# A chunked delta-rule recurrence: state and output terms joined into products over 128 rows, decay applied to the sum

## The chip, the cores and the metric

The kernel runs on one core of one Trainium2 chip. The metric is the device time of one execution in microseconds (us), the median of three runs: 835.27 us before the change (833.85 to 835.98).

The core has five engines that work beside each other: TensorE (PE; its weight loads are shown as PEld), VectorE (DVE), ScalarE (ACT), GpSimd (POOL) and SyncE (SP, which issues nearly all transfers here). They wait for each other by semaphores only.

## The reference, cut to what matters

One inference step of a decoder layer: an input projection, a recurrent branch (RWKV-7), a retention branch, a merge, and a mixture of experts, for 528 prompt tokens and 8 sample tokens. The change touches the recurrence over the prompt alone. Per head (8 heads, 64 values by 64 keys) it is

```
def step(S, inp):                       # S: state [value, key]
    r_t, w_t, k_t, v_t, kk_t, a_t = inp
    sa = einsum('bhvk,bhk->bhv', S, -kk_t)
    S = S * w_t + sa[..., None] * (kk_t * a_t) + v_t[..., None] * k_t
    y = einsum('bhvk,bhk->bhv', S, r_t)
    return S, y
```

w_t is a decay per channel, kk_t a normalised key, a_t a gate.

## The kernel before

The 528 tokens are cut into 9 chunks (CHUNKS, line 33): 8 of C = 64 tokens and a last one of 16. Within a chunk the recurrence is solved in matrix form. The 8 heads lie as 4 pairs (NP = 4, index p), the two heads of a pair (index s) on partitions 0 to 63 and 64 to 127. Operands are scaled by running decays: ep is the decay from the chunk's start up to a token, en its inverse. wk_p makes from them ar (scaled -kk and r) and bk (scaled b = kk*a and k).

The steps of chunk c, each a branch of the engines' loops over STEPS:

- wk_e: ACT makes ep and en (lines 1895, 1896). wk_p: DVE makes bk and ar. wk_d (line 2209): DVE multiplies both halves of bk by the decay up to the chunk's end; the result is bkp.
- wk_a: PE makes the products of keys with keys and queries (line 1499: 64 rows by 64 columns by 128, b in bank 2, k in bank 3), small blocks for a triangular solve (1503, 1507), and transposes v and bkp's b part; wk_k transposes the k part (1527). ACT copies the transposed tiles to tok (line 1909, two copies of 64 partitions for each of v, b, k). DVE masks bank 2 to ab (2225) and bank 3 to kq (2235).
- wk_x, wk_t: the triangular solve in levels, 32x32 blocks on PE, a DVE step behind each.
- wk_r (lines 1565, 1569): the right-hand side, ar times state plus kq times v. wk_sa, wk_y, wk_sb: the two halves of the solution sa; ACT copies sa out of PSUM after wk_sa and after wk_sb, one copy of 128x256 each (1921).
- wk_sp (2254): DVE multiplies the state by the chunk's decay, to stp. wk_s: PE makes the state's increment from two products (1608 keys with sa, 1612 keys with v) and the output from three (1618 with the state, 1622 with sa, 1626 with v). DVE adds increment and stp (2259); ACT copies the output to ly (1926).

Each of these PE products is issued for both heads of a pair one behind the other, on the two diagonal quarters of the array, and each product of 32-bit data appears in the trace as two records of LDWEIGHTS and two of MATMUL (two passes).

The order of the work is one list, STEPS, made by order(); every engine walks through the same list and does what of it is its own. Between the recurrence's steps, take(n) puts n parts of other jobs on PE: parts of the projection in a seven-product form (j_f, line 1322), of branch B's projection (j_bb, 1299), later branch A's projection (j_ba, 1677). Their order and number do not depend on times. In iteration c of the loop at line 358 the front of chunk c+1 (wk_a, solve) is laced with the back of chunk c (wk_r to wk_s). Jobs alternate between PSUM banks 0 and 1, which ACT or DVE empties. Behind the last chunk come the group norms (j_mean, j_var, j_bc), j_ba, the output projection j_out, routing and the experts.

On SP the store of the final state (line 1193) waits for the last DVE step of wk_s; the loads of w_out stand behind it. The loads of the experts' weights stand behind a wait for the last j_ba (line 1208).

Of the kernel before, what the change touches and what calls it, by code (L numbers as in the profile page):

```python
# [21 lines left out]
P = 128  # L22
# [170 lines left out]
def order():  # L193
# [85 lines left out]
    then(46, ("wk_e", 0), *prep(0, ("wk_p", 0), ("wk_p", 1), ("wk_p", 2), ("wk_p", 3), ("wk_d", 0), ("wk_d", 1)))  # L279
# [78 lines left out]
    for c in range(-1, len(CHUNKS) - 1):  # L358
# [7 lines left out]
        s += [("wk_t", c + 1, 2), ("wk_k", c + 1)] + sa + ([("wk_sp", c)] if c >= 0 else [])  # L366
# [13 lines left out]
        s += [("wk_t", c + 1, 8)] + prep(c + 2, ("wk_d", 0)) + take(TAKES[6])  # L380
        if 16 in lev:
            s += [("wk_x", c + 1, 16)] + prep(c + 2, ("wk_p", 2)) + take(TAKES[7])
            s += [("wk_t", c + 1, 16)] + prep(c + 2, ("wk_p", 3), ("wk_d", 1)) + take(TAKES[8], 1) + beside(3)
    r, sa, _, _, st = solved(len(CHUNKS) - 1)
    s += r + take(2, 2) + sa + [("wk_sp", len(CHUNKS) - 1)] + take(2, 2) + st
# [56 lines left out]
def hybrid_step(nc, I, O):  # L442

    with ExitStack() as ctx:
# [33 lines left out]
        ab2 = at(NP * 2 * C, NP, 2, C, start=top[0] - 1024)  # L478
        kq2 = at(NP * 2 * C, NP, 2, C, start=top[0] - 512)
# [25 lines left out]
        tok2 = at(3 * NP * C, 3, NP, C, start=top[0] - 2 * T)  # L505
# [12 lines left out]
        bkp = at(2 * NP * C, 2, NP, C)  # L518
        tp = [at(2 * NP * H, 2, NP, H), tp2]
        ab = [at(NP * 2 * C, NP, 2, C), ab2]  # L520
        kq = [at(NP * 2 * C, NP, 2, C), kq2]
        tok = [at(3 * NP * C, 3, NP, C), tok2]
# [3 lines left out]
        sa = at(NP * C, NP, C)  # L526
        st = at(2 * NP * C, 2, NP, C)
        stp = at(NP * C, NP, C)
# [128 lines left out]
        s_abp = sem("s_abp")  # L657
# [14 lines left out]
        s_sp = sem("s_sp")  # L672
# [108 lines left out]

        def wk(c, s):
            t0, w = CHUNKS[c]
            return t0, w, slice(64 * s, 64 * s + 64), slice(64 * s, 64 * s + w)

# [470 lines left out]
        def _(pe):  # L1256
# [98 lines left out]
            for step in STEPS:  # L1355
# [122 lines left out]
                elif kind == "wk_a":  # L1478
# [14 lines left out]
                    for i in range(2):  # L1493
                        for p in range(NP):
                            for s in range(2):
                                _, _, full, part = wk(c, s)
                                o = psum[part, 1024 + 512 * i + 128 * p:1024 + 512 * i + 128 * p + 128]\
# [15 lines left out]
                    for i in range(2):  # L1513
                        b = 7 - i
                        if i == 1:
                            pe.wait_ge(s_abp, 2 * c + 1)
                        for p in range(NP):
                            src = v_f[:, p, t0:t0 + w] if i == 0 else bkp[:, 0, p, 0:w]
                            last = nc.tensor.transpose(bank(b, 512, w)[:, p * P:(p + 1) * P], src, ident)  # L1519
                        last.then_inc(s_px, 1)  # L1520
                elif kind == "wk_k":
# [3 lines left out]
                    pe.wait_ge(s_abp, 2 * c + 2)  # L1525
                    for p in range(NP):
                        last = nc.tensor.transpose(bank(7, 512, w)[:, p * P:(p + 1) * P], bkp[:, 1, p, 0:w], ident)
                    last.then_inc(s_px, 1)
                elif kind == "wk_x":
# [7 lines left out]
                    for p, s, d, g, rd in tiles_of(c):  # L1537
                        last = mm(psum[g, 2304 + H * p:2304 + H * p + n], ab[c % 2][g, p, 0, rd], tp[c % 2][g, 0, p, 0:n],  # L1538
# [15 lines left out]
                elif kind == "wk_r":  # L1554
# [27 lines left out]
                elif kind == "wk_y":  # L1582
# [3 lines left out]
                    for p, s, d, g, rd in tiles_of(c):  # L1586
                        if d == 0:
                            last = mm(psum[64 * s + H:64 * s + 64, 1536 + 64 * p:1536 + 64 * p + 64], ab[c % 2][g, p, 0, H:C],
                                      sa[g, p, :], start=True, stop=True)
# [9 lines left out]
                elif kind == "wk_s":  # L1599
# [5 lines left out]
                    for p in range(NP):  # L1605
                        for s in range(2):
                            _, w, full, part = wk(c, s)
                            mm(psum[full, 3584 + 64 * p:3584 + 64 * p + 64], tok[q][part, 1, p, :], sa[part, p, :],
                               start=True, stop=False)
                        for s in range(2):  # L1610
                            _, w, full, part = wk(c, s)
                            last = mm(psum[full, 3584 + 64 * p:3584 + 64 * p + 64], tok[q][part, 2, p, :],
                                      tok[q][part, 0, p, :], start=False, stop=True)
                    last.then_inc(s_ps, 1)
                    for p in range(NP):
                        for s in range(2):
                            _, w, full, part = wk(c, s)
                            mm(psum[full, 3072 + 64 * p:3072 + 64 * p + w], st[full, q, p, :], ar[full, q, p, 1, 0:w],
                               start=True, stop=False)
                        for s in range(2):  # L1620
                            _, w, full, part = wk(c, s)
# [1266 lines left out]
```

## Time and profile before

| | |
|---|---|
| median of three runs | 835.27 us (833.85 to 835.98) |
| profiled execution | 832.76 us, of which 831.3 us from the first to the last instruction |
| granted TensorE clock | 0.984 of full over the span |
| PE busy | 801.4 us (96%), 8878 matmul records |
| DVE busy | 431.5 us (52%) |
| ACT busy | 208.7 us (25%) |
| POOL busy | 33.2 us (4%) |
| stretch of the recurrence | first product (L1499) at 274.0 us, last (L1626) at 556.8 us |

"L1608" is line 1608 of the kernel. "A*B CxN" behind a matmul is its array block (rows by columns) and what streams through (partitions by columns). A matmul's own duration holds its way through the array, so the time that a product takes from PE is the distance from its start to the next one's. "issue" as a releaser means that the engine waited for nothing that the profile shows.

### The profile page before, as it was taken

To read this page: it belongs to the slowest core of one execution; us is meant where nothing else is said; L and a number is where in the kernel's file an instruction comes from. 1 tells how busy PE (TensorE), PEld (TensorE's weight loads), DVE (VectorE), ACT (ScalarE), POOL (GpSimd) and SP (SyncE) were. 2 spreads that over 40 slices of the span, in tenths; PEclk is the share of its full clock that TensorE was granted. 3 is DMA by queue.
4 is the path that set the end of the run, shared out by engine and by line. 5 is a ranking of instruction groups with operands and counts; after the bars stand their busy time and mean duration, and the time that the engine had idled before them with its cause. 6 is when DMAs were issued, how large, how long until landed. Compare 5 with 4: busy or idle time off the path is not lost.

```text
span 831.3 us, 20637 instructions
## 1 busy us (share of the span) xinstructions
PE 801.4 (96%) x8878; PEld 557.0 (67%) x8878; DVE 431.5 (52%) x856; ACT 208.7 (25%) x488; POOL 33.2 (4%) x31
## 2 busy tenths in 40 slices
PE   7999999999999999999999999999999879999994
PEld 6877777787768777777777877767787733333331
DVE  6765567688758465556565455436414342111125
ACT  3122222255424211221211332220004411111144
POOL 0000000000000000000000000000000011222221
PEclk9999999999999999999999999999999969999997
DMA  9441322322112102102230012037655579999964
GB/s 334 198 131 56 137 92 78 152 102 102 51 50 91 40 31 64 54 16 64 67 110 28 29 52 68 14 120 299 233 207 203 173 284 421 387 391 388 387 223 182
DMA packets 36393, 126.96 MB, mean 153 GB/s; under 512 B 5736, under 2 KB 16008, under 8 KB 31440
## 3 DMA queue, kind: packets, MB, share of 16 engines
q1 hardware_dynamic: 32416, 115.78, 37.1%
q0 software_dynamic: 3888, 9.87, 4.3%
q8 instruction: 71, 1.16, 0.6%
q14 instruction: 18, 0.15, 0.1%
HBM read 106.31 MB, written 18.68 MB: 150 GB/s over the span
## 4 chain that ended last, share of the span: by engine, by line
PE 89%; DMA 4%; DVE 3%; issue 2%; ACT 1%; SPq 0%; POOL 0%; POOLq 0%; DVEq 0%; ACTq 0%
PE psum L1341 21%; PE psum L1322 12%; PE psum L1677 9%; PE psum L2548 9%; PE psum L2580 4%; PE psum L1299 4%; PE psum L1499 2%; PE psum L1286 2%; PE psum L1275 2%; PE psum L1538 2%; PE psum L1633 1%; PE psum L1551 1%; PE psum L2528 1%; PE psum L1361 1%; PE psum L1548 1%
## 5 line engine op out<-in xcount | busy, mean ns | idle before, releaser
L2004 DVE TENSOR_TENSOR arena<-arena 128x512 f32<-128x512 f32 (+10 forms) x312 | 170.5, 546 | 51.1 <-ACT arena L1776 31.4
L1341 PE MATMUL psum<-arena 128*128 128x268 f32 x784 | 189.5, 393 | 0.0
L1341 PEld LDWEIGHTS psum<-arena 128*128 128x128 f32 x784 | 145.1, 189 | 37.8 <-issue 11.6
L1776 ACT ACTIVATE arena<-psum 128x268 f32<-128x268 f32 (+5 forms) x220 | 85.5, 396 | 306.5 <-PE psum L1341 146.7
L2004 DVE TENSOR_TENSOR arena<-psum,arena 128x256 f32<-128x256 f32 (+5 forms) x170 | 71.6, 425 | 89.1 <-PE psum L1551 22.8
L1322 PE MATMUL psum<-arena 128*128 128x268 f32 x392 | 104.9, 402 | 0.0
L1677 PE MATMUL psum<-arena 128*128 128x268 f32 x384 | 91.0, 391 | 1.6 <-DVE arena L2004 1.2
L2548 PE MATMUL psum<-arena 128*32 128x512 f32 (+1 forms) x640 | 86.1, 600 | 0.5 <-DVE arena L2701 0.3
L1322 PEld LDWEIGHTS psum<-arena 128*128 128x128 f32 x392 | 69.8, 189 | 20.3 <-issue 6.3
L1677 PEld LDWEIGHTS psum<-arena 128*128 128x128 f32 x384 | 71.1, 189 | 17.7 <-issue 3.3
L2701 DVE TENSOR_TENSOR arena<-psum,arena 128x256 f32<-128x256 f32 (+2 forms) x38 | 24.3, 663 | 105.5 <-ACT arena L2615 90.8
L1776 ACT ACTIVATE arena<-arena 128x268 f32<-128x268 f32 (+8 forms) x104 | 44.7, 465 | 106.8 <-PE psum L1689 58.8
L2548 PEld LDWEIGHTS psum<-arena 128*32 128x32 f32 (+1 forms) x640 | 25.2, 116 | 57.8 <-issue 57.2
L2007 DVE SCALAR_TENSOR_TENSOR arena<-arena 128x536 f32<-128x536 f32 (+7 forms) x87 | 49.5, 569 | 13.8 <-DMA arena<-arena 6.4
L1057 POOL DMA_INDIRECT arena<-u_rows,ids x12 | 12.4, 1034 | 728.3 <-PEq L2397 669.6
L2580 PE MATMUL psum<-arena 128*32 128x512 f32 (+1 forms) x288 | 40.2, 596 | 0.0
L1909 ACT ACTIVATE arena<-psum 64x256 f32<-64x256 f32 (+1 forms) x54 | 20.4, 377 | 65.4 <-PE psum L1519 47.2
L2007 DVE SCALAR_TENSOR_TENSOR arena<-psum,arena 128x268 f32<-128x268 f32 (+2 forms) x23 | 10.3, 450 | 49.2 <-PE psum L1677 39.6
L1299 PE MATMUL psum<-arena 128*128 128x268 f32 x128 | 34.4, 401 | 0.0
L2007 DVE SCALAR_TENSOR_TENSOR arena<-arena,psum 128x268 f32<-128x268 f32 (+1 forms) x36 | 18.8, 522 | 23.8 <-PE psum L1677 13.8
L1299 PEld LDWEIGHTS psum<-arena 128*128 128x128 f32 x128 | 22.7, 189 | 6.5 <-issue 1.9
L2004 DVE TENSOR_TENSOR arena<-arena,psum 128x268 f32<-128x268 f32 (+2 forms) x31 | 13.1, 422 | 23.5 <-PE psum L1322 19.7
(207 smaller groups left out, 763.7 us busy)
## 6 DMA issues: line engine op xcount, KB each, us to landing
arena<-in_w_gu SPq DMA_DIRECT2D x16, 2048.0 KB, 20.8
arena<-in_w_in SPq DMA_DIRECT2D x46, 512.0 KB, 4.0
arena<-in_w_dn SPq DMA_DIRECT2D x16, 1024.0 KB, 19.7
arena<-in_w_out SPq DMA_DIRECT2D x2, 2048.0 KB, 15.2
arena<-arena SPq DMA_DIRECT2D x5, 536.0 KB, 6.5
arena<-in_x SPq DMA_DIRECT2D x8, 268.0 KB, 5.0
arena<-arena SPq DMA_DIRECT2D x16, 134.0 KB, 4.4
arena<-in_x SPq DMA_DIRECT2D x1, 2144.0 KB, 15.6
```

Of the source, the lines that this page charges most:

```text
L1275: last = mm(ps, wt[:, i, k, :], u[:, k, cols(hf)], start=(k == 0), stop=(k == KD - 1))
L1299: last = mm(ps, bb_tile(m)[:, k, :], ret_o[:, k, cols(hf)], start=(k == 0), stop=(k == NP - 1))
L1322: last = mm(ps, w[:, k // 2, k % 2, :], x[:, k, :], start=(k == 0 and i in (0, 1, 3)), stop=(k == KD // 2 - 1), skip_group_check=i not in ...
L1341: last = mm(ps, w[:, k, :], x[:, k, :], start=(k == 0 and i in (0, 1, 3)), stop=(k == KD // 2 - 1), skip_group_check=i not in (0, 1, 3))
L1677: last = mm(ps, w[:, k, :], x[:, k, cols(hf)], start=(k == 0), stop=(k == nk - 1))
L1776: run(nc.scalar.activation(out, in_, fn, **kw), s)
L1909: nc.scalar.activation(tok[c % 2][part, i, :, :], src, ACT.Copy).then_inc(s_toks if s else s_act, 1)
L2004: run(v.tensor_tensor(out, a, b, op), s)
L2007: run(v.scalar_tensor_tensor(out, a, sc_, b, op0, op1), s)
L2548: last = mm(bank(2 + i % 2)[part], ue[:, i % 2, k, part], w_gu[x % NWE][:, k, :], start=(k == 0), stop=(k == KD - 1))
L2580: last = mm(bank(down_bank(e) + q)[part], hht(e)[:, f, part], w_dn[x % NWE][:, f, 512 * q:512 * q + 512], start=(f == 0), stop=(f == 1))
L2701: v.tensor_tensor(out, x, y, op).then_inc(s, 1)
```

## The change

- The decay to the chunk's end is taken out of the keys. wk_d and bkp go; the transposes take bk itself. wk_sp and stp go: the new state is (increment + old state) times the decay, two DVE steps at wk_s. The decay is a small tile of its own, e_end, made by a third ACT step in wk_e (128x4).
- The transposed b and k of a head go to keys[:, p, s, :], b on one half of the partitions and k on the other; sa and v go to vals[:, p, s, :] in the same places (head 0: b and sa on partitions 0 to 63, k and v on 64 to 127; head 1 the other way). The masked products are ak, laid out alike: line 1499's products for k are written to the other half than before, with head s in bank 2+s.
- With that, keys with sa and keys with v are one product over 128 rows, and so are the outputs' sa and v terms. The right-hand side's v term is taken over 128 rows too, with zeros where sa will stand; POOL writes these zeros (18 memsets), behind wk_s of chunk c-2.
- ACT's copy of sa becomes two, one for each head, in 32 partitions each.

```diff
# order(): the steps wk_d and wk_sp are taken out; everything else keeps its place
# new helper
+        def masked(c, a):
+            w = CHUNKS[c][1]
+            x = psum[:, 1024:2048].rearrange("t (s p a k) -> t p s a k", p=NP, s=2, a=2)[:, :, :, a, 0:w]
+            return ak[c % 2][:, :, :, a, 0:w], x, cc("ai", 2, C)[:, a, 0:w].unsqueeze(1).unsqueeze(1).broadcast_to([P, NP, 2, w])
# GpSimd
+            for c in range(NCH):
+                if c < 2:
+                    job_done(pool, ("j_w", len(PAIRS) - 1, SEVEN - 1))
+                    pool.wait_ge(s_copy, 16 * (4 * RH + 1))
+                else:
+                    pool.wait_ge(s_ps, 2 * c - 2)
+                for s in range(2):
+                    x = half(s, C) if CHUNKS[c][1] == C else slice(0, P)
+                    nc.gpsimd.memset(vals[c % 2][x, :, s, :], 0.0).then_inc(s_zero, 1)
+                pool.wait_ge(s_zero, 2 * c + 2)
# TensorE, wk_a
-                                o = psum[part, 1024 + 512 * i + 128 * p:1024 + 512 * i + 128 * p + 128]\
+                                o = psum[half(abs(s - i), w), 1024 + 512 * s + 128 * p:1024 + 512 * s + 128 * p + 128]\
# TensorE, wk_r
+                    pe.wait_ge(s_zero, 2 * c + 2)
+                    for p in range(NP):
+                        for s in range(2):
+                            _, w, _, part = wk(c, s)
+                            mm(psum[part, 3072 + 64 * p:3072 + 64 * p + 64], ak[q][:, p, s, 0, 0:w], vals[q][:, p, s, :],
+                               start=(p == 0), stop=False, skip_group_check=True)
                     for p in range(NP):
                         for s in range(2):
                             _, w, full, part = wk(c, s)
-                            mm(psum[part, 3072 + 64 * p:3072 + 64 * p + 64], ar[full, q, p, 0, 0:w], st[full, q, p, :],
-                               start=True, stop=False)
-                        for s in range(2):
-                            _, w, full, part = wk(c, s)
-                            last = mm(psum[part, 3072 + 64 * p:3072 + 64 * p + 64], kq[q][part, p, 0, 0:w],
-                                      tok[q][part, 0, p, :], start=False, stop=True)
+                            last = mm(psum[part, 3072 + 64 * p:3072 + 64 * p + 64], ar[full, q, p, 0, 0:w], st[full, q, p, :],
+                                      start=False, stop=True, skip_group_check=True)
# TensorE, wk_s
-                            mm(psum[full, 3584 + 64 * p:3584 + 64 * p + 64], tok[q][part, 1, p, :], sa[part, p, :],
-                               start=True, stop=False)
-                        for s in range(2):
-                            _, w, full, part = wk(c, s)
-                            last = mm(psum[full, 3584 + 64 * p:3584 + 64 * p + 64], tok[q][part, 2, p, :],
-                                      tok[q][part, 0, p, :], start=False, stop=True)
+                            _, _, full, _ = wk(c, s)
+                            last = mm(psum[full, 3584 + 64 * p:3584 + 64 * p + 64], keys[q][:, p, s, :], vals[q][:, p, s, :],
+                                      start=True, stop=True)
                     last.then_inc(s_ps, 1)
                     for p in range(NP):
                         for s in range(2):
-                            _, w, full, part = wk(c, s)
-                            mm(psum[full, 3072 + 64 * p:3072 + 64 * p + w], st[full, q, p, :], ar[full, q, p, 1, 0:w],
-                               start=True, stop=False)
+                            _, w, full, _ = wk(c, s)
+                            mm(psum[full, 3072 + 64 * p:3072 + 64 * p + w], vals[q][:, p, s, :], ak[q][:, p, s, 1, 0:w],
+                               start=(p == 0), stop=False, skip_group_check=True)
+                    for p in range(NP):
                         for s in range(2):
-                            mm(psum[full, 3072 + 64 * p:3072 + 64 * p + w], sa[part, p, :], ab[q][part, p, 1, 0:w],
-                               start=False, stop=False)
-                        for s in range(2):
-                            last = mm(psum[full, 3072 + 64 * p:3072 + 64 * p + w], tok[q][part, 0, p, :],
-                                      kq[q][part, p, 1, 0:w], start=False, stop=True)
+                            _, w, full, _ = wk(c, s)
+                            last = mm(psum[full, 3072 + 64 * p:3072 + 64 * p + w], st[full, q, p, :], ar[full, q, p, 1, 0:w],
+                                      start=False, stop=True, skip_group_check=True)
# ScalarE, wk_e
-                    if c >= 2:
-                        act.wait_ge(s_sp, c - 1)
+                    if c >= 3:
+                        act.wait_ge(s_st, c - 1)
+                    f(e_end[:, c % 3], ly[:, :, t0 + w - 1], ACT.Exp, scale=-DECAY, s=s_e)
# ScalarE, wk_sa and wk_sb
-                    f(sa, psum[:, 3328:3584].rearrange("t (p k) -> t p k", p=NP), s=s_sa)
+                    for s in range(2):
+                        x = slice(64 * s + (0 if kind == "wk_sa" else H), 64 * s + (min(CHUNKS[c][1], H) if kind == "wk_sa" else C))
+                        nc.scalar.activation(vals[c % 2][x, :, s, :], psum[x, 3328:3584].rearrange("t (p k) -> t p k", p=NP),
+                                             ACT.Copy).then_inc(s_sa if s else s_act, 1)
...
# VectorE
-                    tt(bkp[:, i, :, 0:w], bk[:, q, i, :, 0:w], bc(ep[:, q, :, w], w), s=s_abp)
-                    tt(ab[c % 2][:, :, :, 0:w], b2[:, :, :, 0:w], ai, s=s_tri)
+                    tt(*masked(c, 0), s=s_tri)
-                        tt(kq[c % 2][:, :, :, 0:w], bank(3).rearrange("t (p a k) -> t p a k", p=NP, a=2)[:, :, :, 0:w],
-                           pairs(cc("ai", 2, C)[:, :, 0:w]), s=s_tri)
+                        tt(*masked(c, 1), s=s_tri)
-                    tt(stp, st[:, q], bc(ep[:, q, :, CHUNKS[c][1]], C), s=s_sp)
-                    tt(st[:, 1 - q], bank(7, 256).rearrange("t (p k) -> t p k", p=NP), stp, ALU.add, s=s_st)
+                    tt(st[:, 1 - q], bank(7, 256).rearrange("t (p k) -> t p k", p=NP), st[:, q], ALU.add)
+                    tt(st[:, 1 - q], st[:, 1 - q], bc(e_end[:, c % 3], C), s=s_st)
```

## Rows read from the trace of the kernel before

**Rows 1.** The page's parts 1 and 4, whole span: busy time, and the chain that ended last.

```profile
PE 801.4 (96%) x8878; PEld 557.0 (67%) x8878; DVE 431.5 (52%) x856; ACT 208.7 (25%) x488; POOL 33.2 (4%) x31
PE 89%; DMA 4%; DVE 3%; issue 2%; ACT 1%; SPq 0%; POOL 0%; POOLq 0%; DVEq 0%; ACTq 0%
```

**Rows 2.** Windows: us; busy of PE, PEld, DVE, ACT, POOL; clock; DMA share, GB/s.

```profile
305.00:545.00 240.00, 239.37 (x5180) 182.86 (x5179) 129.52 (x274) 54.91 (x145) 0.00 (x0) 1.00 0.16 49
```

**Rows 3.** Waits, 305 to 545 us: who for whom, us in total, times, longest.

```profile
DVE arena L2004 <- PE psum L1322: 23.2, 21, 2.5
...
PEld psum L1538 <- issue: 10.6, 30, 0.4
...
PEld psum L1322 <- DVE arena L2004: 1.1, 3, 0.4
```

**Rows 4.** Timeline of PE, wk_s of chunk 3: start, us, line, block, records merged.

```profile
411.40 0.33 PE L1608 MATMUL psum<-arena 64*64 64x64 f32 x4
411.57 0.28 PE L1612 MATMUL psum<-arena 64*64 64x64 f32 x4
...
412.38 0.28 PE L1618 MATMUL psum<-arena 64*64 64x64 f32 x4
...
413.88 0.72 PE L1299 MATMUL psum<-arena 128*128 128x268 f32 x2
```

**Rows 5.** Timeline of PE, wk_r of chunk 4.

```profile
428.46 0.33 PE L1565 MATMUL psum<-arena 64*64 64x64 f32 x4
428.63 0.28 PE L1569 MATMUL psum<-arena 64*64 64x64 f32 x4
...
429.54 0.70 PE L1633 MATMUL psum<-arena 128*128 128x512 f32 x1
```

**Rows 6.** Timeline of PE, the shape 128*64 (L1662), and plain 128*128 passes.

```profile
561.31 0.39 PE L1677 MATMUL psum<-arena 128*128 128x268 f32 x1
561.63 1.04 PE L1662 MATMUL psum<-arena 128*64 128x244 f32 x8
562.60 0.94 PE L1677 MATMUL psum<-arena 128*128 128x268 f32 x3
...
585.63 4.68 PE L1677 MATMUL psum<-arena 128*128 128x268 f32 x20
```

**Rows 7.** Timeline of PE, wk_r of the last chunk (16 tokens).

```profile
543.10 0.29 PE L1565 MATMUL psum<-arena 64*16 64x64 f32 x4
543.32 0.29 PE L1569 MATMUL psum<-arena 16*16 16x64 f32 x4
...
544.85 0.72 PE L1322 MATMUL psum<-arena 128*128 128x268 f32 x2
```

**Rows 8.** Timeline of PE, wk_s of the last chunk.

```profile
553.65 0.33 PE L1608 MATMUL psum<-arena 16*64 16x64 f32 x4
...
556.97 0.72 PE L1677 MATMUL psum<-arena 128*128 128x268 f32 x2
```

**Rows 9.** Timeline of PE, wk_y of chunk 3 (blocks off the diagonal).

```profile
405.14 0.63 PE L1588 MATMUL psum<-arena 32*32 32x64 f32 x15
```

**Rows 10.** Groups by line and form on ACT, 305 to 545 us: busy us, mean ns.

```profile
L1909 ACT ACTIVATE arena<-psum 64x256 f32<-64x256 f32 x40 | 15.1, 378 | 46.1 <-PE psum L1519 34.4 <-PE psum L1527 11.1
```

**Rows 11.** Timeline of ACT in chunk 3: the copies of sa after wk_sa and wk_sb.

```profile
403.20 0.39 ACT L1776 ACTIVATE arena<-psum 128x256 f32<-128x256 f32 x1
...
408.04 0.39 ACT L1776 ACTIVATE arena<-psum 128x256 f32<-128x256 f32 x1 [3.85 <-PE psum L1596]
```

**Rows 12.** Groups by line and form on DVE, 305 to 545 us.

```profile
L2004 DVE TENSOR_TENSOR arena<-arena 128x256 f32<-128x256 f32 x44 | 18.8, 427 | 1.5
```

**Rows 13.** Timeline of POOL, up to 700 us.

```profile
670.09 1.17 POOL L1057 DMA_INDIRECT arena<-u_rows,ids  x1 [669.65 <-PEq L2397]
```

**Rows 14.** Waits of the DMA queues on SP, 500 to 831 us.

```profile
SPq L692 <- DVE arena L2007: 29.1, 1, 29.1
```

More of the change, by code:

```diff
@@ L278, in order @@
     then(30, ("kkr", 1))
-    then(46, ("wk_e", 0), *prep(0, ("wk_p", 0), ("wk_p", 1), ("wk_p", 2), ("wk_p", 3), ("wk_d", 0), ("wk_d", 1)))
+    then(46, ("wk_e", 0), *prep(0, ("wk_p", 0), ("wk_p", 1), ("wk_p", 2), ("wk_p", 3)))
     for n in range(NRP, len(PAIRS)):
@@ L365, in order @@
         s += [("wk_x", c + 1, 2)] + r + take(TAKES[1], 1)
-        s += [("wk_t", c + 1, 2), ("wk_k", c + 1)] + sa + ([("wk_sp", c)] if c >= 0 else [])
+        s += [("wk_t", c + 1, 2), ("wk_k", c + 1)] + sa
         s += ([("wk_e", c + 2)] if c + 2 < len(CHUNKS) else []) + take(TAKES[2], 1)
@@ L379, in order @@
             side += norms(1)
-        s += [("wk_t", c + 1, 8)] + prep(c + 2, ("wk_d", 0)) + take(TAKES[6])
+        s += [("wk_t", c + 1, 8)] + take(TAKES[6])
         if 16 in lev:
             s += [("wk_x", c + 1, 16)] + prep(c + 2, ("wk_p", 2)) + take(TAKES[7])
-            s += [("wk_t", c + 1, 16)] + prep(c + 2, ("wk_p", 3), ("wk_d", 1)) + take(TAKES[8], 1) + beside(3)
+            s += [("wk_t", c + 1, 16)] + prep(c + 2, ("wk_p", 3)) + take(TAKES[8], 1) + beside(3)
     r, sa, _, _, st = solved(len(CHUNKS) - 1)
-    s += r + take(2, 2) + sa + [("wk_sp", len(CHUNKS) - 1)] + take(2, 2) + st
+    s += r + take(2, 2) + sa + take(2, 2) + st
     side += [("j_mean", 6)] + norms(2)
@@ L477, in hybrid_step @@
         up_g = at(512)
-        ab2 = at(NP * 2 * C, NP, 2, C, start=top[0] - 1024)
-        kq2 = at(NP * 2 * C, NP, 2, C, start=top[0] - 512)
+        ak2 = at(2 * NP * 2 * C, NP, 2, 2, C, start=top[0] - 1024)
         u = at(KD * T, KD, T)
@@ L504, in hybrid_step @@
         gd = at(T)
-        tok2 = at(3 * NP * C, 3, NP, C, start=top[0] - 2 * T)
+        keys2 = at(2 * NP * C, NP, 2, C, start=top[0] - 2 * T)
         tp2 = at(2 * NP * H, 2, NP, H, start=top[0] - 2 * T + 3 * NP * C)
@@ L517, in hybrid_step @@
         bk = at(2 * 2 * NP * C, 2, 2, NP, C)
-        bkp = at(2 * NP * C, 2, NP, C)
+        keys = [at(2 * NP * C, NP, 2, C), keys2]
         tp = [at(2 * NP * H, 2, NP, H), tp2]
-        ab = [at(NP * 2 * C, NP, 2, C), ab2]
-        kq = [at(NP * 2 * C, NP, 2, C), kq2]
-        tok = [at(3 * NP * C, 3, NP, C), tok2]
+        ak = [at(2 * NP * 2 * C, NP, 2, 2, C), ak2]
+        vals0 = at(2 * NP * C, NP, 2, C)
+        e_end = at(3 * NP, 3, NP)
+        top[0] += NP * C - 3 * NP
         xl = at(NP * H, NP, H)
@@ L780, in hybrid_step, with half @@
         LEV0 = [sum(NLEV[:c]) for c in range(NCH)]
+        def half(s, w):
+            return slice(64 * s, 64 * s + w)
         def wk(c, s):
@@ L1587, in _ @@
                         if d == 0:
-                            last = mm(psum[64 * s + H:64 * s + 64, 1536 + 64 * p:1536 + 64 * p + 64], ab[c % 2][g, p, 0, H:C],
-                                      sa[g, p, :], start=True, stop=True)
+                            last = mm(psum[64 * s + H:64 * s + 64, 1536 + 64 * p:1536 + 64 * p + 64], ak[c % 2][g, p, s, 0, H:C],
+                                      vals[c % 2][g, p, s, :], start=True, stop=True)
                     last.then_inc(s_py, 1)
@@ L1902, in _ @@
                         act.wait_ge(s_ps, 2 * c - 2)
+                    if CHUNKS[c][1] < C and kind == "wk_a":
+                        act.wait_ge(s_zero, 2 * c + 2)
                     for i in (0, 1) if kind == "wk_a" else (2,):
@@ L1908, in _ @@
                                 .rearrange("t (p s k) -> t p s k", p=NP, s=2)[:, :, s, :]
-                            nc.scalar.activation(tok[c % 2][part, i, :, :], src, ACT.Copy).then_inc(s_toks if s else s_act, 1)
+                            to = (keys if i else vals)[c % 2][half(s if i == 1 else 1 - s, w), :, s, :]
+                            nc.scalar.activation(to, src, ACT.Copy).then_inc(s_toks if s else s_act, 1)
                             if s == 0:
@@ L2193, in _ @@
                     if i == 0:
-                        dve.wait_ge(s_e, 2 * c + 2)
+                        dve.wait_ge(s_e, 3 * c + 3)
+                    if i == 0 and c >= 2:
+                        dve.wait_ge(s_px, 3 * c - 3)
                     if i == 2 and c >= 2:
@@ L2202, in _ @@
                         tt(ar[:, q, :, 1, 0:w], r_f[:, :, x], ep[:, q, :, 1:w + 1], s=s_ab)
-                elif kind == "wk_d":
-                    _, c, i = step
-                    q = c % 2
-                    _, w, _, _ = wk(c, 0)
-                    if c and i == 0:
-                        dve.wait_ge(s_px, 3 * c)
-                    tt(bkp[:, i, :, 0:w], bk[:, q, i, :, 0:w], bc(ep[:, q, :, w], w), s=s_abp)
                 elif kind == "wk_a":
@@ L2216, in _ @@
                     tpc = tp[c % 2]
-                    b2 = bank(2).rearrange("t (p a k) -> t p a k", p=NP, a=2)
-                    ai = pairs(cc("ai", 2, C)[:, :, 0:w])
                     n = min(w, H)
@@ L2250, in _ @@
                     tt(y1, psum[:, 1536:1792].rearrange("t (p k) -> t p k", p=NP), rr, ALU.add, s=s_y1)
-                elif kind == "wk_sp":
-                    c = step[1]
-                    q = c % 2
-                    tt(stp, st[:, q], bc(ep[:, q, :, CHUNKS[c][1]], C), s=s_sp)
                 elif kind == "wk_s":
```

25 lines of the change are left out of this document (10 added, 15 removed).

## The prediction

> **What bounds the kernel now.** I read the page's busy times and its chain first. PE is busy for 801.4 of 831.3 us, and 89% of the chain that ended last is PE [rows 1]: the reader is to see that an engine other than PE can be made faster without anything ending earlier. Busy time on PE hides gaps, so the stretch of the recurrence comes next: of the 240 us from 305 to 545, PE is busy for 239.37, DVE for 129.52, ACT for 54.91, and the clock is granted in full [rows 2]. Then the waits of that stretch [rows 3]. DVE waits for PE by the tens of us (23.2 us on one line alone). PE's weight loads wait for DVE 1.1 us on the line where it is most, and its five such rows add up to 3.6 us. The waits of PEld for "issue" (10.6 us in 30 cases, at most 0.4) stand where the block's shape changes; they are priced below. So this stretch costs what PE issues, and a product taken away counts in full, whereas work taken from DVE counts for 3.6 us at most.
>
> **What a pair of products costs.** In wk_s of chunk 3 the four groups L1608 and L1612 (8 pairs of heads' products, two passes each) last from 411.40 to 412.38, the twelve pairs of L1618 to L1626 from there to 413.88 [rows 4]. Four records start within 0.117 us, though one of them lasts over 0.2 us, so the two heads' blocks run side by side and a pair costs 0.117 us.
>
> **What a change of shape costs.** Plain passes follow each other in (4.68 - 0.39) / 19 = 0.226 us. Ahead of the 128*64 block the distance is 561.63 - 561.31 = 0.32, that is 0.094 more [rows 6]. The first pass behind a change is also longer: the first L1565 group takes 0.17 us to the next start in place of 0.117 [rows 5]. A change into a block of half width thus costs 0.094 + 0.05 = 0.145 us.
>
> **PE, the 8 full chunks.** wk_s had 20 pairs: 4 x (2 for the state + 3 for the output). It gets 4 x (1 + 2) = 12, which takes away 8 x 0.117 = 0.936 us. Its shape now changes once within, from 128 rows (joined products) to 64 rows (the state's term): + 0.145. wk_r keeps 8 pairs, four of them now over 128 rows, and gains one such change: + 0.145. Net per chunk: 0.936 - 0.290 = 0.646 us, in 8 chunks 5.2 us. I take a 128-row pair of 64 columns at 0.117 like the 64-row pair. No row has this shape at 64 columns. The nearest is L1662 (128*64, 244 columns, eight records): from 561.63 to 562.60 is 0.97 us; less 0.145 for its own change and what follows, some 0.83 for four passes, 0.207 each. Eight passes one behind the other would have taken 1.6 us, so blocks that share all rows and split the columns do run side by side, and the time goes by the columns streamed: 64 columns would take 0.054, the measured 0.058 of the 64-row pass. The bounds are 0.117 (side by side) and 0.234 (one behind the other).
>
> **PE, the last chunk.** With 16 tokens, products of 64 and of 16 rows alternate, and each alternation is a change: wk_r lasts 544.85 - 543.10 = 1.75 us [rows 7], against 429.54 - 428.46 = 1.08 in a full chunk [rows 5]; wk_s lasts 556.97 - 553.65 = 3.32 against 2.48 [rows 8, 4]. After the change one alternation is left in each. wk_r becomes 1.08 + 0.145 = 1.22 (saves 0.53); wk_s 12 x 0.117 + 0.05 + 0.145 + 0.094 = 1.69 (saves 1.63), with the pairs of 16 columns taken at the price of 64, the upper bound. Together 2.15 us.
>
> **wk_a.** As many products, the same shape, but the k products now go from one half of the rows to the other half of the columns. I cost that at nothing: wk_y's blocks are off the diagonal already, and its 15 records start within 0.63 - 0.21 = 0.42 us, 0.06 for a pair's pass as in any of these groups [rows 9]. Were they one behind the other, the four pairs would cost 0.86 us more per chunk; that goes into the third rival.
>
> **DVE.** Three steps of 128x256 at 0.427 us go per full chunk (two of wk_d, wk_sp), one comes (the state times e_end) [rows 12]: over 9 chunks some 7.7 us less. Nothing ends earlier for it, apart from part of the 3.6 us of waits; I take 0 and keep 1 us for the range. The masks have as many elements as before. The new state is later by that second step, 0.46 us, but its product is complete 4 pairs earlier, 0.47 us, so it is there when it was, and its next reader, wk_r of the following chunk, stands some 15 us behind. SP's store of the final state and the loads of w_out behind it keep their place for the same reason.
>
> **ACT.** One copy of sa becomes two: 32 partitions instead of 128, but the time goes by the 256 elements (64 partitions took 378 ns) [rows 10], so + 0.38 us until PE may go on. After wk_sa the copy ended at 403.59 and wk_y started near 405.1, 1.5 us on; after wk_sb it ended at 408.43 and wk_s started at 411.40, 3 us on [rows 11, 9, 4]. No other chunk has less than 1.5 and 1.8. The cover is the two parts of other jobs that PE has in between; without it the cost would be 2 x 0.38 x 8 = 6 us. Queued behind the second copy are wk_e, with one step more (128x4, under 0.3 us), and the next job's eviction, due about 2 us later. wk_e in turn no longer waits for wk_sp. In all ACT gets some 8 us more work, on 54.91 of 240.
>
> **POOL.** 18 memsets; wk_r waits for them. No row has one of this size; the longest POOL operation before 700 us takes 1.17 us [rows 13], so between 0 and 1.2 us each. They are released by wk_s of chunk c-2 and needed by wk_r of chunk c, a whole iteration (30 us) and more later; in the last chunk the copies of v need them, 9 us after the release. Cost 0, cover 9 us or more. Nothing else is queued on POOL until routing.
>
> **Sum.** 5.2 + 2.15 = 7.3 us. Behind the recurrence everything is released by PE and DVE in turn: the queue of the experts' weights waits 29.1 us for the last j_ba [rows 14], so it moves along with PE, and the loads of w_out hang on the final state in the same way. The profiled execution took 832.76 us (span 831.3, 1.5 around it), 2.5 below the median of the runs: it would go to 825.4, and the median from 835.27 to 827.9.
>
> **Rivals.**
> 1. *Weights no longer load behind the products (slower).* Two heads' 64-row blocks never share a row; the joined blocks share all 128. If a load then had to wait for the running products, each pass would cost what the first pass behind a change costs, 0.05 us more [rows 5]. Per chunk 8 + 16 = 24 such passes: 1.2 us, over nine chunks 10.8 - 7.3 = 3.5 us slower, 838.8. It decides from 7.3 / 216 = 0.034 us per pass. Against it: L1662's passes of 0.207 have loads that share all rows, and they are hidden, though behind 244 columns, not 64. The Trainium skill, page "TensorE: Matmul & The Clock Gate", section "Part 3: Packing small matmuls", says that a weight load overlaps running products only where its row group differs; by that rule this rival would hold. The trace at 244 columns does not agree, and no row shows 64. Chance 0.07.
> 2. *The gain is waited away.* If a chain through ACT and DVE sets the pace of the full chunks, PE only idles for the 0.65 us that it saved, and the last chunk's 2.15 us are left: 833.1. For it: ACT gets longer at both hand-overs. Against it: slack of 1.5 us where 0.4 is needed, and DVE waits for PE, not PE for DVE [rows 3]. Chance 0.11.
> 3. *Blocks with common rows run one behind the other.* 12 pairs per chunk at 0.117 more: 12.6 - 7.3 = 5.3 us slower, 840.6. L1662 speaks against it. Chance 0.04.
>
> **How the numbers follow.** Forecast 0.78, rivals 0.11, 0.07 and 0.04. The forecast's own range is 825.5 to 830.5: the shape changes may cost double (-2.6), DVE's waits give up to 1, and the three runs spread over 2. To hold 8 in 10 I take 825.0 to 833.2, which takes in the second rival. What this kernel's measurement can tell from no change is about 0.3%, 2.5 us. Faster by more: 0.78; within: 0.11, the second rival; slower: 0.11.
>
> **What would show it.** The first start in wk_s to the next job's start should be about 1.69 us in a full chunk and about 1.7 in the last; wk_r about 1.22 in both; starts of the two 128-row blocks of a pair within 10 ns, pairs 0.117 apart. No wait of PE for ACT's second copy or for POOL. The distance from the first L1499 to the first j_out should shrink by 7 us and the rest of the span keep its length. A 128-row pair of 0.15 us or more, or wk_y starting right at the end of an ACT copy, would make me wrong.

## The result

The changed kernel took 822.78 us (median of four runs, 821.78 to 823.72), beside 834.56 us for the kernel before in the same comparison (833.22 to 835.98): ratio 0.9858, 95% interval 0.9836 to 0.9881, or 9.9 to 13.7 us less. The forecast was 827.9 us, 7.3 less, so its sign was right and the gain too small by 4.5 us. The measured time is 5.1 us under the forecast one; the rest of that is the starting point, 835.27 in the forecast and 834.56 here. The profiled execution took 823.23 us, span 821.7, against 832.76 and 831.3 before.

The page after, parts 1 and 4 [rows 1]: PE still holds nine tenths of the chain that ended last. The trace has 288 matmul records fewer (8878 - 8590).

```profile
PE 790.3 (96%) x8590; PEld 545.2 (66%) x8590; DVE 424.4 (52%) x838; ACT 215.3 (26%) x514; POOL 38.8 (5%) x49
PE 90%; DMA 4%; DVE 3%; issue 2%; ACT 2%; POOL 0%; SPq 0%; POOLq 0%; DVEq 0%; ACTq 0%
```

The same window as in [rows 2]: PE's idle time in it grew from 0.6 to 1.5 us (0.9 of it one stop in the last chunk's front, below). ACT's work in it grew by 10.6 us, but the window reaches further into the shorter program; from the first wk_a product to the job behind the last wk_s, ACT has 71.6 us where it had 65.1, 6.5 more. The clock is granted in full.

```profile
305.00:545.00 240.00, 238.55 (x4967) 178.51 (x4967) 125.34 (x263) 65.51 (x175) 4.30 (x14) 1.00 0.17 53
```

The waits from 305 to 536 us [rows 3]: as before, DVE waits for PE by the tens of us and PE's weight loads for DVE by about one on a line.

```profile
DVE arena L2022 <- PE psum L1338: 21.1, 19, 2.7
...
PEld psum L1338 <- DVE arena L2022: 1.1, 3, 0.4
```

Timeline of PE in wk_s of chunk 3, to be held against [rows 4]. L1623 is the joined product for the state, L1629 the joined one for the output, L1634 the state's term. From 407.96 to the next job at 409.65 it is 1.69 us, where it was 2.48. The sixteen records of L1623 (8 passes, each with one record for either head of a pair) take 0.51 to the next line: a pass of two 128-row blocks takes 0.058 once the first is over.

```profile
407.96 0.69 PE L1623 MATMUL psum<-arena 128*64 128x64 f32 x16
408.47 0.64 PE L1629 MATMUL psum<-arena 128*64 128x64 f32 x16
409.04 0.68 PE L1634 MATMUL psum<-arena 64*64 64x64 f32 x16
409.65 0.49 PE L1315 MATMUL psum<-arena 128*128 128x268 f32 x1
```

wk_r of a full chunk [rows 5]: 365.49 - 364.27 = 1.22 us, where it was 1.08.

```profile
364.27 0.69 PE L1579 MATMUL psum<-arena 128*64 128x64 f32 x16
364.88 0.68 PE L1584 MATMUL psum<-arena 64*64 64x64 f32 x16
365.49 0.49 PE L1315 MATMUL psum<-arena 128*128 128x268 f32 x1
```

The last chunk [rows 7, 8]: wk_r lasts 537.53 - 536.41 = 1.12 us (1.75 before), wk_s 547.95 - 546.34 = 1.61 (3.32 before).

```profile
536.41 0.63 PE L1579 MATMUL psum<-arena 128*16 128x64 f32 x16
...
537.53 0.49 PE L1338 MATMUL psum<-arena 128*128 128x268 f32 x1
...
546.34 0.69 PE L1623 MATMUL psum<-arena 128*64 128x64 f32 x16
...
547.95 0.49 PE L1685 MATMUL psum<-arena 128*128 128x268 f32 x1
```

So far it is as forecast. What the forecast had put at nothing is wk_a. Timeline of PE in the kernel before, front of chunk 3 (L1499 the products, L1503 the first small blocks):

```profile
359.99 1.98 PE L1499 MATMUL psum<-arena 64*64 64x128 f32 x32
361.90 0.46 PE L1503 MATMUL psum<-arena 64*32 64x32 f32 x32
```

and in the kernel after (L1515 the same products, L1519 the blocks):

```profile
357.78 1.60 PE L1515 MATMUL psum<-arena 64*64 64x128 f32 x32
359.32 0.46 PE L1519 MATMUL psum<-arena 64*32 64x32 f32 x32
```

The same 32 records of the same shape take 1.91 us to the next line before and 1.54 after. Their single starts show how. Before, sixteen passes of two records start one behind the other, 0.10 to 0.11 apart (0.16 behind the first), and only the first pair of records lasts 0.320 us (the others about 0.269). After, a pair of 0.320 comes twice: at 357.784 and again at 358.288, when five passes have started. From 358.386 to 358.670, pairs start every 0.05 to 0.06. The view of windows for these two lines alone, from 0.50 us behind the first start (us; busy PE and PEld with the records under way; clock; DMA), first after, then before:

```profile
358.28:358.70 0.42, 0.42 (x20) 0.42 (x18) 1.00 0.00 0
360.49:360.91 0.42, 0.42 (x12) 0.42 (x10) 1.00 0.00 0
```

The records don't say which of them are b and which k, but the starts fit two rows of eight passes, each with 0.16 behind its first pass and 0.11 between the others: b from 357.784, k from 358.288. So read, the first k pass, whose two quarters of the array are not those of the b products, starts while three b passes have yet to start. In the last chunk, where the blocks behind the products have a line of their own, the order is seen without such a reading: records of L1519 start ahead of the last ones of L1515, which stands before it in the program. In the kernel before, L1503 there follows the last of L1499.

```profile
514.02 0.19 PE L1519 MATMUL psum<-arena 64*16 64x16 f32 x2
514.03 0.19 PE L1515 MATMUL psum<-arena 64*16 64x32 f32 x2
```

By the steps, over nine chunks, from start to next start (us):

| | before | after | difference | forecast |
|---|---|---|---|---|
| wk_s | 23.14 | 15.16 | -7.98 | -7.96 |
| wk_r | 10.38 | 10.94 | +0.56 | +0.63 |
| wk_a | 29.80 | 27.71 | -2.09 | 0 |

In wk_a the 8 full chunks give 0.37 to 0.38 each, 3.00. The last chunk gives 0.91 back: PE stood still for 0.88 us between two of its last products, at a place where the profile shows nothing that it waited for.

```profile
514.23 0.35 PE L1523 MATMUL psum<-arena 64*16 64x16 f32 x14
515.46 0.21 PE L1523 MATMUL psum<-arena 64*16 64x16 f32 x2 [0.88 <-issue]
```

ACT, chunk 3 [rows 11]: the two copies of sa behind wk_sa end at 400.39 and wk_y starts at 401.65, 1.26 us on; those behind wk_sb end at 405.39, 2.6 us ahead of wk_s. No chunk has less than 1.26 and 1.4. POOL's 18 memsets take 0.31 us each (part 5 of the page).

```profile
399.63 0.76 ACT L1935 ACTIVATE arena<-psum 32x256 f32<-32x256 f32 x2
400.42 0.83 ACT L1784 ACTIVATE arena<-arena 128x4 f32<-128x4 f32 x3
404.60 0.79 ACT L1935 ACTIVATE arena<-psum 32x256 f32<-32x256 f32 x2 [3.35 <-PE psum L1611]
```

```profile
L1265 POOL MEMSET arena<- 64x256 f32 (+1 forms) x18 | 5.5, 312 | 500.1 <-PE psum L1357 268.0
```

### The profile page after: what moved, and what is told of

It is laid out like the page before. It is cut to its first block, busy times and chain, and to the rows that moved or that the text cites. A ratio compares the mean times of both kernels' runs of the same rounds, so it can differ in the third digit from the quotient of the medians.

```text
span 821.7 us, 20089 instructions
## 1 busy us (share of the span) xinstructions
PE 790.3 (96%) x8590; PEld 545.2 (66%) x8590; DVE 424.4 (52%) x838; ACT 215.3 (26%) x514; POOL 38.8 (5%) x49
## 4 chain that ended last, share of the span: by engine, by line
PE 90%; DMA 4%; DVE 3%; issue 2%; ACT 2%; POOL 0%; SPq 0%; POOLq 0%; DVEq 0%; ACTq 0%
PE psum L1357 22%; PE psum L1338 12%; PE psum L1685 9%; PE psum L2555 9%; PE psum L2587 4%; PE psum L1315 4%; PE psum L1302 2%; PE psum L1291 2%; PE psum L1551 2%; PE psum L1515 2%; PE psum L1641 1%; PE psum L1564 1%; PE psum L2535 1%; PE psum L1377 1%; PE psum L1442 1%
## 5 line engine op out<-in xcount | busy, mean ns | idle before, releaser
L2022 DVE TENSOR_TENSOR arena<-arena 128x512 f32<-128x512 f32 (+9 forms) x294 | 163.2, 555 | 50.6 <-ACT arena L1784 31.5
L1784 ACT ACTIVATE arena<-psum 128x268 f32<-128x268 f32 (+5 forms) x203 | 79.1, 397 | 277.6 <-PE psum L1357 146.6
L2022 DVE TENSOR_TENSOR arena<-psum,arena 128x256 f32<-128x256 f32 (+5 forms) x170 | 71.6, 425 | 91.2 <-PE psum L1564 23.4
L1784 ACT ACTIVATE arena<-arena 128x268 f32<-128x268 f32 (+10 forms) x113 | 45.7, 444 | 105.6 <-PE psum L1697 59.0
L2555 PEld LDWEIGHTS psum<-arena 128*32 128x32 f32 (+1 forms) x640 | 25.2, 116 | 58.0 <-issue 57.4
L1265 POOL MEMSET arena<- 64x256 f32 (+1 forms) x18 | 5.5, 312 | 500.1 <-PE psum L1357 268.0
L2587 PEld LDWEIGHTS psum<-arena 128*32 128x32 f32 (+1 forms) x288 | 10.8, 115 | 21.3 <-issue 21.3
```

The lines of the kernel that those rows point to most:

```text
L1784: run(nc.scalar.activation(out, in_, fn, **kw), s)
L2022: run(v.tensor_tensor(out, a, b, op), s)
L2555: last = mm(bank(2 + i % 2)[part], ue[:, i % 2, k, part], w_gu[x % NWE][:, k, :], start=(k == 0), stop=(k == KD - 1))
L2587: last = mm(bank(down_bank(e) + q)[part], hht(e)[:, f, part], w_dn[x % NWE][:, f, 512 * q:512 * q + 512], start=(f == 0), stop=(f == 1))
```

## The experiments

Two theories are tested for wk_a. Theory Q: the four quarters of the array (64 rows by 64 columns) take their passes independently. A product for a free quarter doesn't wait for products queued ahead of it for another. Against it stands theory B: the gain in wk_a comes from the PSUM banks, since each head now has a bank of its own. Each run below has the kernel before beside it on the same chip; that kernel's median was 834.33 in the comparison with the changed kernel again, the two runs behind it and the one with all four quarters; 834.28 in that of the doubled pairs, the alternating shapes, DVE's work and the kernel before again; 832.63 in that of the other three.

**The changed kernel again** (no edit).

> The changed kernel itself once more, for a second profile and more runs beside the kernel before. Every theory: near 822.8 us, 10 to 13.5 us under the kernel before. If the 1.05 us stop between two of L1523's products in the last chunk's wk_a belongs to the program, it is there again at the same place; if it is chance, it is gone. If the 1.4 us that the routing lost is chance, the stretch from final_state to gate_up (14.6 us in this profile, 15.8 in that of before) comes out at another length.

822.26 us, ratio 0.9856 (0.9837 to 0.9874). The stop in the last chunk is all but gone; L1523's records follow each other to the transposes within 0.55:

```profile
513.77 0.62 PE L1523 MATMUL psum<-arena 64*16 64x16 f32 x16
514.32 1.04 PE L1533 MATMUL psum<-arena 128*16 128x128 f32 x8
```

The last chunk's wk_a takes 1.94 us in this execution and 2.76 in the first one of the same kernel, so the stop's length belongs to the execution. That it comes at all may still belong to the changed program: in the ten profiles of it and its variants this wk_a takes 1.67 to 2.76, in the three of the kernel before and its variant 1.85, 1.85 and 1.67, without a stop there (they have one of 0.24 to 0.34 us at another place, L1633). What PE waits for is not shown. The end of routing, from the first product of the retention branch's final state (L1748; L1740 before) to the first one on the gathered rows (L2535; L2528), took 16.18 us here and 15.75 in the first profile; the expectation measures it from another point.

**wk_a's products back to the old quarters.**

```diff
-   o = psum[half(abs(s - i), w), 1024 + 512 * s + 128 * p: ...]
+   o = psum[half(s, w), 1024 + 512 * i + 128 * p: ...]
```

> Changed kernel with wk_a's products written where the kernel before wrote them: k to the same half as b, banks by kind. The masks then read other quarters, so the values are wrong; the work is the same. Theory Q (free quarters: the k products lie in the two quarters of the array that the b products leave free, and start while b's last passes still run): wk_a back from 3.12 to 3.49 us in the 8 full chunks and 0.14 more in the last, 3.1 us in all, so 825.9 where the changed kernel has 822.8. Theory B (banks: the gain comes from each head having a bank of its own): the same. Theory N (the 3 us of wk_a don't reach the end, and the rest of the 11.8 is noise): no change of the total.

825.87 us (0.9898, 0.9882 to 0.9915), 3.6 above the run of the changed kernel beside it, and the products take 1.91 us again. The 3 us do reach the end, and theory N falls. What is left of the change without wk_a is 834.33 - 825.87 = 8.5 us (7.1 to 9.8 by the interval); the forecast's 7.3 lies within.

```profile
357.79 1.98 PE L1515 MATMUL psum<-arena 64*64 64x128 f32 x32
359.70 0.46 PE L1519 MATMUL psum<-arena 64*32 64x32 f32 x32
```

**New quarters, old banks.**

```diff
-   o = psum[half(abs(s - i), w), 1024 + 512 * s + 128 * p: ...]
+   o = psum[half(abs(s - i), w), 1024 + 512 * i + 128 * p: ...]
```

> Changed kernel with wk_a's products in the free quarters, as it has them, but in banks by kind (b in one, k in the other) as the kernel before has them. The masks read other blocks, so the values are wrong; the work is the same. Theory Q: wk_a stays at 3.12 us, the total at 822.8. Theory B: wk_a back to 3.49 us in each full chunk, the total 3.1 us up, 825.9.

822.18 us (0.9854, 0.9836 to 0.9872), and the products take 1.53. Banks by head or by kind make no difference, and theory B falls. Not tried is a single bank: in both layouts the two products that write the same partitions (b of one head, k of the other) lie in different banks.

```profile
357.24 1.60 PE L1515 MATMUL psum<-arena 64*64 64x128 f32 x32
358.77 0.46 PE L1519 MATMUL psum<-arena 64*32 64x32 f32 x32
```

**That part of the change alone, in the kernel before.**

```diff
-   o = psum[part, 1024 + 512 * i + 128 * p: ...]
+   h = 64 * abs(s - i)
+   o = psum[h:h + w, 1024 + 512 * i + 128 * p: ...]
```

> Kernel before with one part of the change alone: the k products of wk_a go to the other half of the columns (banks by kind as they are). The masks read other blocks, so the values are wrong; the work is the same. Theory Q: wk_a 3.12 in place of 3.49 in each of 8 chunks, 2.9 to 3.1 us in all, against 834 for the kernel before 831. Rival (the gain in wk_a needs what else the change did there, such as the wait for wk_d that went): 834.

829.25 us, against 832.63 beside it: ratio 0.9955 (0.9942 to 0.9968), 3.4 us less. wk_a takes 3.12 us here too, though wk_d and the wait for it are still there, so the gain needs nothing else of the change.

```profile
331.46 1.60 PE L1500 MATMUL psum<-arena 64*64 64x128 f32 x32
332.99 0.46 PE L1504 MATMUL psum<-arena 64*32 64x32 f32 x32
```

**All four quarters from the start.** In the changed kernel as it is:

```diff
-   for i in range(2):
-       for p in range(NP):
+   for p in range(NP):
+       for i in range(2):
            for s in range(2):
```

> Changed kernel with wk_a's loops swapped: for each pair of heads first the two b products, then the two k products, so that all four quarters have work from the second product on. Theory Q: from the first product to the first small block it takes some 0.05 + 8 x 0.105 + 0.20 = 1.09 us in place of 1.53 (before 1.91), 0.44 less in each of 8 chunks and about 0.1 in the last: 3.6 us, total 819.2. Theory B: nothing changes, 822.8. Theory H (only a boundary between two blocks of products overlaps, by the two or three passes that PE can hold ahead): the alternation b, k, b, k gives at most what is there now, 3.12 us, or more where each change of quarter costs the 0.05 of a first pass: 16 x 0.05 = 0.8 per chunk more, 829.

819.34 us (0.9818, 0.98 to 0.9836), where theory Q gave 819.2. The products take 357.14 - 356.10 = 1.04 us: 0.82 from the first of eight double passes to the start of the last, and 0.22 to the next line, as if k cost nothing. Theory H falls: changing the quarter is no change of shape and costs no first pass each time.

```profile
356.10 1.11 PE L1515 MATMUL psum<-arena 64*64 64x128 f32 x32
357.14 0.46 PE L1519 MATMUL psum<-arena 64*32 64x32 f32 x32
```

**Control: the same order on the old quarters.** The edits of the second run and the swapped loops together.

> Control: wk_a's k products back on the same quarters as b (as in the run that gave 825.9), and the loops swapped as well. The masks read other blocks, so the values are wrong. Theory Q: with only two quarters in use the order of the products does not matter, wk_a stays at 3.49 and the total at 825.9. Rival (the swapped order gains by itself, as both kinds of a pair stream the same columns): some 3.4 us less, 822.5.

826.19 us (0.992, 0.99 to 0.994, beside 832.63); without the swap it was 825.87, in another comparison. The products take 331.72 - 329.82 = 1.90 us, as without the swap: the order helps only where the quarters differ. (The window of this view ends behind eleven of L1519's 32 records.)

```profile
329.82 1.97 PE L1515 MATMUL psum<-arena 64*64 64x128 f32 x32
331.72 0.29 PE L1519 MATMUL psum<-arena 64*32 64x32 f32 x11
```

**Quarters in place of the join, in wk_r.** On top of the swapped loops:

```diff
 # TensorE, wk_r
-   mm(psum[part, 3072 + 64 * p: ...], ak[q][:, p, s, 0, 0:w], vals[q][:, p, s, :], start=(p == 0), stop=False)
+   x = half(1 - s, C)
+   mm(psum[part, 3584 + 64 * p: ...], ak[q][x, p, s, 0, 0:w], vals[q][x, p, s, :], start=True, stop=True)
 # the state's term behind it for the same p, start=True; wk_k waits for s_rr of the chunk before
 # VectorE, wk_r
+   tt(rr, bank(7, 256).rearrange(...), rr, ALU.add, s=s_rr)
```

> The kernel with wk_a's loops swapped (819.3 us), and in wk_r the join undone in favour of the free quarters: the v term over 64 rows on the two quarters that the state's term leaves free, in a bank of its own (7), the state's term in bank 6, pair by pair; ACT copies bank 6 as before and DVE adds bank 7 to it (one step of 128x256, some 0.43 us, per chunk). No change of shape is left inside wk_r. Theory Q: all four quarters run side by side, 8 passes of 0.058 each with a first one of 0.1, and the change of shape behind: some 0.65 us in place of 1.23, 0.55 us less in each of 9 chunks, 5 us, 814.4; DVE's step is hidden behind the two parts of other jobs ahead of wk_k. Rival O (one set behind the other): 16 passes of 0.058, 1.08 us as in the kernel before, 1.4 us in all, 818. Rival W (the right-hand side is late by DVE's step, and wk_k and wk_sa wait for it): up to 0.8 us per chunk later, 819 to 821.

814.48 us, against 832.63 beside it: ratio 0.9772 (0.975 to 0.9793), 4.9 us under the kernel with the swapped loops alone (819.34). That one ran in another comparison; by the two ratios (0.9818 and 0.9772) it is 3.8, and by the rows of wk_r 5.4 over nine chunks (10.94 to 5.58). Rivals O (818) and W (819 to 821) fall either way. Starts of the four quarters' records, timeline of PE (L1583 the v term, L1587 the state's): each pass has both within 0.02 us, and wk_r lasts 390.21 - 389.58 = 0.63.

```profile
389.58 0.27 PE L1583 MATMUL psum<-arena 64*64 64x64 f32 x2
389.60 0.27 PE L1587 MATMUL psum<-arena 64*64 64x64 f32 x2
389.69 0.23 PE L1583 MATMUL psum<-arena 64*64 64x64 f32 x2
389.70 0.22 PE L1587 MATMUL psum<-arena 64*64 64x64 f32 x2
...
390.21 0.49 PE L1339 MATMUL psum<-arena 128*128 128x268 f32 x1
```

This is the fastest version here. In wk_r it takes back the join of the change: where two products of 64 rows lie on different quarters, they cost what one joined product does, and the change of shape in between is saved as well.

**The price of a joined pair.** In wk_s of the changed kernel the joined products for the state and for the output are issued twice.

> Changed kernel with each joined product of wk_s issued twice (the second makes the same values again): 8 pairs more per chunk, 72 in all. Theory P (a pair's two 128-row blocks run side by side, and a pair that PE issues counts in full): 2 passes of 0.058 us each, 0.117 per pair, 0.93 per chunk, 8.4 us in all, 831.2. Theory W (the time saved there is waited away elsewhere, so that added time would be taken from the wait): under 3 us more. Theory S (blocks with common rows run one behind the other): 0.234 per pair, 16.8 us in all, 839.6.

830.78 us (0.9952, 0.9939 to 0.9966), 8.5 above 822.26. Timeline of PE in wk_s: one more pair (four records) every 0.115 to 0.12 us. Theory P holds, and S (the forecast's third rival) and W (its second) fall.

```profile
411.71 0.34 PE L1623 MATMUL psum<-arena 128*64 128x64 f32 x4
411.87 0.29 PE L1627 MATMUL psum<-arena 128*64 128x64 f32 x4
411.99 0.29 PE L1623 MATMUL psum<-arena 128*64 128x64 f32 x4
412.11 0.29 PE L1627 MATMUL psum<-arena 128*64 128x64 f32 x4
```

**The price of a change of shape.** Joined pair and state's pair alternate in wk_r and wk_s:

```diff
     for p in range(NP):
         ... joined pair
-    for p in range(NP):
         ... state's pair
```

> Changed kernel with the products in wk_r and wk_s alternating by pair: the joined pair, then the state's pair, four times, in place of four and four (in wk_s behind the state's increment). Same products, six changes of shape more in each of the two steps. By the price used in the forecast (0.094 ahead of the change and 0.05 in the first pass behind it, 0.145) 0.87 us more in each step, 18 steps: 15.7 us, 838.5. Rival: only the change into the smaller block costs, and the way back is hidden: half, 7.8 us, 830.6. Rival: the first passes overlap with the pair before, as the quarters do in wk_a, and a change costs next to nothing: 823.

837.03 us (1.0034, 1.0021 to 1.0047), 14.8 above 822.26. That is 0.2 to 0.5% slower than the kernel before, with fewer products than it has. Timeline of wk_r: four records of one shape take 0.265, not 0.117, so a change costs 0.15. The forecast's 0.145 holds; both rivals fall.

```profile
398.28 0.34 PE L1579 MATMUL psum<-arena 128*64 128x64 f32 x4
398.55 0.33 PE L1583 MATMUL psum<-arena 64*64 64x64 f32 x4
398.81 0.34 PE L1579 MATMUL psum<-arena 128*64 128x64 f32 x4
```

**DVE's work put back.** In wk_p, bk's halves and ar's first half are made twice.

> Changed kernel with three of DVE's steps of each chunk done twice (bk's two halves and the first half of ar: 3 x 0.43 us, over 9 chunks 11.5 us of DVE work, more than the 7.7 us that the change took away). Forecast's theory (PE alone sets the pace, DVE's relief is worth nothing): 822.5 to 823.3. Rival D (the part of the gain that the PE lines don't account for, some 1.5 us, is DVE's relief): 824.5 or more.

822.96 us, ratio 0.9861 (0.9845 to 0.9877), the runs from 822.75 to 823.7, against 821.75 to 823.42 for the run without it. DVE was busy 10.7 us more (part 1 of the page) and the median is 0.7 us higher, within the scatter of the runs; rival D needed 824.5.

```profile
PE 791.5 (96%) x8590; PEld 545.4 (66%) x8590; DVE 435.1 (53%) x865; ACT 215.4 (26%) x514; POOL 38.8 (5%) x49
```

**The kernel before again** (no edit).

> The kernel before once more, for a second profile. Over its eleven runs so far it has a median of 834.3 us, and its profiled execution of 832.76 us was its fastest but one. If the 1.0 to 1.4 us that final_state (the stretch from the output projection to routing) takes longer in that profile belong to the kernel, they are here again (16.4 us against 15.0 to 15.4 in the profiles of the changed kernel and its variants); if they are chance, final_state comes out near 15.2. The span should be about 1.5 us longer than the profiled 831.3, and the stage that holds the difference is then the stage that varies.

833.11 us, ratio 0.999 (0.9978 to 1.0002). The end of routing took 16.65 us here and 17.19 in the first profile. PE's wait in it for the gathered rows was 4.45 us here and 5.00 in the first profile, and 3.56 and 3.99 in the two of the changed kernel; but one variant of the changed kernel (the joined pairs twice) had 16.91 and 4.72, above this one.

## Why the prediction was wrong

**The step that failed is wk_a, the term put at nothing.** The prediction costed the moved k products "at nothing": as many products, the same shape, off the diagonal no slower than on it. Each of these holds. What it didn't ask is what the b products leave free. They occupy two quarters, and moving k to the other two lets the two kinds overlap. The term is a gain of 0.37 us per full chunk: 3.0 us by the rows, 3.6 by the total when it is undone, 3.4 when it is done alone. The bounds given for it reached only towards a loss (0.86 us per chunk, into the third rival); a gain was not in them.

The rows to see it were there. In [rows 4] the two heads' blocks, on different quarters, run side by side, and k in the old wk_a was issued to the same two quarters as b. And the view of [rows 9] has 15 records of wk_y because the sixteenth started ahead of four of wk_x's (L1538), which stand before it in the program but on other blocks:

```profile
405.10 0.21 PE L1588 MATMUL psum<-arena 32*32 32x64 f32 x1
405.10 0.21 PE L1538 MATMUL psum<-arena 32*32 32x32 f32 x4
```

**What was right.**
- Pairs: wk_s forecast at 1.69 and measured at 1.69 in a full chunk, wk_r 1.22 and 1.23; the last chunk's 1.69 and 1.22 measured at 1.61 and 1.12, within 0.1 us.
- A 128-row pair of 64 columns at 0.117, which no row of before showed: 0.118 by the doubled pairs, (2.63 - 1.69) / 8. That disposes of the first rival as well: the blocks share all rows, and with a pass every 0.058 us their weight loads stayed hidden at 64 columns too, so the rule quoted there from the Trainium skill, "TensorE: Matmul & The Clock Gate", section "Part 3: Packing small matmuls", does not hold in this trace.
- A change of shape at 0.145: 0.147 in wk_r of the run with alternating shapes, (2.11 - 1.23) / 6. The change from 64 rows to 128 was taken at the same price as the other way round, and there they differ by at most 0.01.
- DVE 0, ACT's second copy hidden (1.26 us of cover left), POOL's memsets hidden. ACT's added work, put at some 8 us, was 6.5.

**What stays open.** The rows give 8.0 - 0.6 + 3.0 = 10.4 us, without the stop in the last chunk. The measured difference was 11.8 (9.9 to 13.7), and 12.1 in the second comparison, so 1.4 to 1.7 us of it have no cause shown; with wk_a undone 1.1 us are left over, 8.5 against 7.4 by the rows. The forecast looked for a recurrence 7 us shorter and an unchanged rest. From the first wk_a product to the job behind the last wk_s, the first profiles have 282.96 us before and 273.75 after (9.2 less, with the stop), the second ones 283.25 and 272.61 (10.6 less); the rest of the span shrank by 0.4 and 1.0 us. Part of what is open may be the wait for the gathered rows, about 0.8 us longer in the profiles of the kernel before and of its variant (the end of routing takes 16.6 to 17.2 us there, and 15.7 to 16.2 in nine of the ten others); part of it may be scatter, as the kernel before had medians from 832.6 to 834.6 in four comparisons. No run tells these apart.

## What to carry to other kernels

When products are moved to other rows or columns of the array, ask what runs beside them in the blocks that they leave and enter, not only how many they are: a gain can come from there as well as a loss. Issue small products so that neighbours in the order use different quarters, and keep one shape together, as a change of shape cost here what more than two passes of 64 columns cost. When an edit is costed at nothing, give it a bound on the side of the gain too.

## What the runs showed of the hardware

- Products of 64x64 blocks on all four quarters ran beside each other: 32 records of 128 columns took 1.04 us when the four alternated, 1.91 on two quarters. In wk_a, as in wk_r of the fastest run (0.63 us in place of 1.23), two products that wrote the same partitions side by side had different PSUM banks.
- Where their blocks differ, products started out of the program's order: the first k pass, read from the starts, came 0.504 us after the first b pass, ahead of three passes that stand before it in the program; in the last chunk L1519 started at 514.02, records of L1515 still at 514.03 to 514.10.
- The change between shapes (128*64 to 64*64 and back) cost about 0.15 us each way at the full clock, against 0.058 for a pass of 64 columns.
